# Four modulation columns reach DRAM through a TensorE transpose and one row store, instead of four column stores

### What does this kernel compute?

```python
m_lat = jnp.split(jax.nn.silu(c) @ w_ada[l] + b_ada[l], N_MOD, axis=-1)   # 9 vectors of 1024
h_lat = ffn_sublayer(h_lat, norm_pre[l, 0], norm_post[l, 0], m_lat[0], m_lat[1], m_lat[2],
                     ffn1_w_in[l], ffn1_w_out[l])
...
a_lat = modulate(rmsnorm(h_lat, norm_pre[l, 1]), m_lat[3], m_lat[4])
y_lat, y_ctx = token_mixing(a_lat, a_ctx, angles, p, not last)            # softmax heads | gated linear heads
h_lat = h_lat + m_lat[5][:, None, :] * rmsnorm(y_lat, norm_post[l, 1])
h_lat = ffn_sublayer(h_lat, norm_pre[l, 2], norm_post[l, 2], m_lat[6], m_lat[7], m_lat[8],
                     ffn2_w_in[l], ffn2_w_out[l])

def ffn_sublayer(x, g_pre, g_post, shift, scale, gate, w_in, w_out):
    h = modulate(rmsnorm(x, g_pre), shift, scale)          # modulate: h * (1 + scale) + shift
    a, b = jnp.split(h @ w_in, 2, axis=-1)
    y = (jax.nn.silu(a) * b) @ w_out
    return x + MACARON_WEIGHT * gate[:, None, :] * rmsnorm(y, g_post)
```

### What does the change do?

The four stores leave the stream. GpSimd later copies the columns side by side into a zeroed 128x128 tile, TensorE turns it in one transpose at a new step "rw" (after "kT", bank 6), ScalarE copies the 32 rows out of PSUM, and one DMA stores 32 rows of 512 bytes to `row_d`. SyncE issues that store after the load of `wq`, and reads the rows back where it did before. The new step takes a turn of bank 6, so all later steps on banks 6 and 7 change places.

```diff
-        row_d = nc.dram_tensor("row_d", [4, D], F32).ap()
+        row_d = nc.dram_tensor("row_d", [4 * DK, P], F32).ap()
...
+        row_cols = put("row_cols", [P, P], F32, at=kb(169) + 832)
+        row_turned = put("row_turned", [4 * DK, P], F32)
...
-            [("tm", 0), ("gT", 0), ("zo", 0), ("kT", 0), ("ld", 0), ...
+            [("tm", 0), ("gT", 0), ("zo", 0), ("kT", 0), ("rw", 0), ("ld", 0), ...
...
-            elif kind in ("z", "E", "S", "T", "kvs", "V", "qT", "pv", "o"):
+            elif kind in ("rw", "z", "E", "S", "T", "kvs", "V", "qT", "pv", "o"):
                 turn((kind, i), 6 + six % 2)
...
                 if kind == "rope":
                     sp.wait_ge(ada_mul, ADA_A + len(UNITS))
                     sp.dma_start(rope[:, :], rope_wa).then_inc(rope_in, 16)
-                    sp.wait_ge(gains_done, 4)
-                    for i, col in enumerate((gain_post[:, 1], gain_pre[:, 2], mods[:, 6], gain_post[:, 2])):
-                        sp.dma_start(row_d[i].rearrange("(k p) -> p k", p=P), col[:, :, 0],
-                                     allow_slow_non_contiguous=True).then_inc(row_out, 16)
...
+            freed(sp, ("rw", 0))
+            sp.dma_start(row_d, row_turned[:, :]).then_inc(row_out, 16)
...
             freed(sp, ("o", 0))
-            sp.wait_ge(row_out, 16 * 4)
+            sp.wait_ge(row_out, 16)
             for i, row in enumerate((rows[:, 0], rows[:, 1], rows[:, 2], row_last[:, :])):
-                sp.dma_start(row, row_d[i].partition_broadcast(P)).then_inc(rows_in, 16)
+                src = row_d[i * DK:(i + 1) * DK].rearrange("k p -> (k p)")
+                sp.dma_start(row, src.partition_broadcast(P)).then_inc(rows_in, 16)
...
+            def rw(_):                                   # TensorE
+                acc = claim(pe, ("rw", 0))
+                pe.wait_ge(row_set, 1)
+                pe.transpose(acc[:, 0:P], row_cols[:, :], ident).then_inc(b_full(("rw", 0)), 1)
...
+            def rw(_):                                   # ScalarE
+                src = full(act, ("rw", 0))
+                copy(row_turned[:, :], src[0:4 * DK, 0:P]).then_inc(b_free(("rw", 0)), 1)
...
             full(pool, ("og", 0))
+            link(pool, "pool", pool.memset(row_cols[:, :], 0.0))
+            pool.wait_ge(gains_done, 4)
+            for i, col in enumerate((gain_post[:, 1], gain_pre[:, 2], mods[:, 6], gain_post[:, 2])):
+                last = pool.tensor_copy(row_cols[:, i * DK:(i + 1) * DK], col[:, :, 0])
+            last.then_inc(row_set, 1)
             pool.memset(gla_zero[:, :], 0.0).then_inc(filled, 1)
```

More of the change, by code:

```diff
@@ L255, in build @@
         tmp = put("tmp", [P, D], F32, at=kb(4))
+        row_cols = put("row_cols", [P, P], F32, at=kb(169) + 832)
+        row_turned = put("row_turned", [4 * DK, P], F32)
+        assert plan["at"] <= kb(171)
         G_SLOTS = 4
@@ L1486, in build @@
         STEPS = (
-            [("tm", 0), ("gT", 0), ("zo", 0), ("kT", 0), ("ld", 0), ("ld", 1), ("tm", 1), ("lv", 0), ("ld", 2), ("G", 0),
+            [("tm", 0), ("gT", 0), ("zo", 0), ("kT", 0), ("rw", 0), ("ld", 0), ("ld", 1), ("tm", 1), ("lv", 0), ("ld", 2), ("G", 0),
              ("tm", 2), ("lv", 1), ("ld", 3), ("tm", 3), ("lv", 2), ("ld", 4)] +
@@ L1625, in build @@
                              "t2_mm", "u2_hi_s", "u2_lo_s", "y2_mm"))
-        stored, row_out, rows_in = sem("stored"), sem("row_out"), sem("rows_in")
+        stored, row_set, row_out, rows_in = sem("stored"), sem("row_set"), sem("row_out"), sem("rows_in")
         KS_LOADS, LOADS = 4, 20
@@ L2015, in second_tensor @@
             do = {"h": h, "kq": lambda x: kq(*x), "own": own_col, "y": lambda s: y_product(pe, s), "ps": lambda x: norm_sum(pe, n2, *x),
-                  "sum": lambda n: norm_total(pe, n2, n), "gT": gT, "kT": kT, "zo": zo_,
+                  "sum": lambda n: norm_total(pe, n2, n), "gT": gT, "kT": kT, "rw": rw, "zo": zo_,
                   "tm": tm, "tmv": lambda t: tm(t, ("gv",)), "tmk": lambda t: tm(t, ("gk",)),
@@ L2296, in skip @@
                 pass
-            do = {"gT": gT, "kT": kT, "zo": zo_, "tm": tm, "tmv": lambda t: tmv(t) if t != 8 else None,
+            do = {"gT": gT, "kT": kT, "rw": rw, "zo": zo_, "tm": tm, "tmv": lambda t: tmv(t) if t != 8 else None,
                   "tmk": lambda t: tm(t) if t == 8 else tmk(t),
```

### What did one profiled run look like?

How to read it: one execution, slowest core, us unless ns; L and a number is a source line. 1 busy time by engine, 2 the same in 40 slices (tenths; PEclk the granted TensorE clock), 3 DMA queues, 4 the chain that set the end, 5 groups by cost and what they waited for, 6 DMA issues and landing times.

```text
span 1350.0 us, 17118 instructions; the slowest of 8 cores (1328.5 to 1350.0 us)
## 1 busy us (share of the span) xinstructions
PE 1260.4 (93%) x6326; PEld 1033.1 (77%) x6326; DVE 917.2 (68%) x1360; ACT 545.0 (40%) x842; POOL 249.1 (18%) x358
## 2 busy tenths in 40 slices
PE   7799799999999999999999959999989999996996
PEld 2378688888888888888788847799678787575885
DVE  2867588878788887887766517887773343447884
ACT  3463222322222322323464316364562334346673
POOL 0035334434233333434100100000002100000000
PEclk9889899999999999999999989999999999997998
DMA  9523666766666676666797777476430000247891
GB/s 285 161 86 109 219 219 205 228 200 199 212 208 219 218 223 185 221 219 192 235 313 239 179 74 254 164 247 214 160 102 21 1 17 1 105 176 280 286 340 44
DMA packets 98101, 245.04 MB, mean 182 GB/s; under 512 B 15585, under 2 KB 29281, under 8 KB 95073
## 3 DMA queue, kind: packets, MB, share of 16 engines
q1 hardware_dynamic: 90274, 220.86, 51.5%
q0 software_dynamic: 7744, 23.08, 5.6%
HBM read 205.87 MB, written 38.03 MB: 181 GB/s over the span
## 4 chain that ended last, share of the span: by engine, by line
PE 65%; DVE 14%; DMA 12%; issue 5%; ACT 4%; SPq 0%; DVEq 0%; ACTq 0%
PE bank L61 19%; PE bank L63 18%; PE bank L62 18%; DMA ada_w<-in_w_ada 7%; DVE ada_w L356 2%; DVE u_f L980 2%; DMA yw_raw<-in_f_out 2%; PE bank L612 1%; DVE s_lo L717 1%; PE bank L1977 1%; DMA x<-in_x_t 1%; DMA yu_raw<-u_op 1%; PE bank L462 1%; DMA shift_w<-in_w_shift 1%; DVE v L994 1%
## 5 line engine op out<-in xcount | busy, mean ns | idle before, releaser
L61 PE MATMUL bank<-b_hi,s_hi 128*128 128x512 f32 x624 | 248.9, 399 | 9.1 <-DVE s_lo L717 5.2
L62 PE MATMUL bank<-b_lo,s_hi 128*128 128x512 f32 x624 | 244.6, 392 | 0.0
L63 PE MATMUL bank<-b_hi,s_lo 128*128 128x512 f32 x624 | 244.0, 391 | 0.0
L61 PEld LDWEIGHTS bank<-b_hi,s_hi 128*128 128x128 f32 x624 | 118.2, 189 | 35.1 <-DVE s_lo L717 5.6
L61 PE MATMUL bank<-yu_hi,yw_hi 128*128 128x512 f32 x308 | 122.0, 396 | 20.7 <-DVE yu_lo L1273 18.6
L63 PEld LDWEIGHTS bank<-b_hi,s_lo 128*128 128x128 f32 x624 | 117.9, 189 | 25.2
L62 PEld LDWEIGHTS bank<-b_lo,s_hi 128*128 128x128 f32 x624 | 118.2, 189 | 24.0 <-issue 1.7
L356 DVE CUSTOM_DVE_ANT_0 ada_w<-ada_w,cond_context 128x1024 f32<-128x1024 f32 x80 | 100.8, 1260 | 40.4 <-DMA ada_w<-in_w_ada 40.0
L63 PE MATMUL bank<-yu_hi,yw_lo 128*128 128x512 f32 x308 | 121.1, 393 | 0.0
L62 PE MATMUL bank<-yu_lo,yw_hi 128*128 128x512 f32 x308 | 120.8, 392 | 0.0
L61 PE MATMUL bank<-bc_hi,s_hi 128*128 128x256 f32 x352 | 103.7, 295 | 10.7 <-DVE v L999 5.9
(11 more groups left out here) (323 smaller groups left out, 2763.5 us busy)
## 6 DMA issues: line engine op xcount, KB each, us to landing
ada_w<-in_w_ada SPq DMA_DIRECT2D x80, 512.0 KB, 4.4
w_raw<-in_f_in SPq DMA_DIRECT2D x44, 512.0 KB, 6.2
g_raw<-in_f_in SPq DMA_DIRECT2D x11, 2048.0 KB, 13.5
yu_raw<-u_op SPq DMA_DIRECT2D x77, 256.0 KB, 4.4
w2s<-in_f_out POOLq DMA_DIRECT2D x88, 128.0 KB, 4.4
w_s<-w2s POOLq DMA_DIRECT2D x44, 256.0 KB, 3.3
u_op<-v SPq DMA_DIRECT2D x44, 256.0 KB, 4.9
yw_raw<-w_s SPq DMA_DIRECT2D x44, 256.0 KB, 3.5
```

The costliest lines, as they stand in the source:

```text
L61: pe.matmul(acc, w[0], x[0], start=start, stop=False)
L62: pe.matmul(acc, w[0], x[1], start=False, stop=False)
L63: return pe.matmul(acc, w[1], x[0], start=False, stop=stop)
```

### How long did it take before?

| what | value |
|---|---|
| measured time, median of 3 | 1347.22 us (1346.32 to 1352.5) |
| profiled execution, slowest core (core 1) | 1350.0 us |
| spans of cores 0 to 7, us | 1338.4, 1350.0, 1331.2, 1348.5, 1346.2, 1332.2, 1328.5, 1345.8 |
| busy on core 1 | TensorE 93%, VectorE 68%, ScalarE 40%, GpSimd 18% |
| DMA packets under 512 B on core 1, whole span | 15585 of 98101 |
| the four column stores on core 1, issue | 778.2 to 791.5 us |
| the same, time to landing | 4.0 KB each; 16.4 to 24.0 us |
| first issue of a column store, cores 0 to 7 | 763.2, 778.2, 761.8, 773.7, 775.1, 761.2, 760.6, 768.7 us |
| a `yw_raw` load, median to landing, 750 to 780 us | 4.3 us |
| TensorE busy between 780 and 820 us (of 40), cores 0 to 7 | 28.88, 23.45, 30.49, 25.34, 27.94, 30.42, 31.46, 25.14 us |
| granted clock on core 1, 800 to 820 us; 820 to 860 us | 0.66; 1.00 |
| ScalarE copy of `gk` (128x256) out of PSUM, at 1019.0 us | 0.366 us |
| GpSimd's wait for `mask_raw` near 1010 us | 4.3 us |

### Did it help?

New time over old: 0.9861, so faster.

The changed kernel took 1331.93 us (median of 4 runs, 1327.59 to 1335.41) beside 1349.86 us for the kernel before in the same rounds: a ratio of 0.9861, 95% interval 0.9831 to 0.989, so about 1.4% faster. The profiled execution after is 1328.4 us long on core 1, again the slowest, where it was 1350.0 us; the cores span 1317.8 to 1328.4 us.

A forecast was written before the change was run, and what follows sets the result against it. TensorE was taken to bound the stretch as long as the weight stream keeps up. For core 1, 1347.2 - 16.5 - 2 + 0.5 = 1329 us, given as 1330 us, range 1323 to 1340.

The forecast's parts named there:

- TensorE bounds the stretch: Around the column stores, TensorE is full up to 780 us and from 820 us; between, core 1 loses 16.55 us of 40.
- The slow clock after the gap: After starving, TensorE on core 1 resumes at a clock of 0.60 to 0.72, costing some 2 us more.
- The early cores: Cores other than the long 1, 3, 4 and 7: predicted to lose 8.5 to 11.1 us in the same 40 us.
- The load that starved ahead of the core's own stores: Stream load issued at 766.01 us, taking 20.45 us; blamed on four other cores' packets in the shared path, expected to go.
- SyncE is held while it issues them: At the column stores, issuing one holds SyncE 9.09 us, and the next stream load takes 6.37 us to issue.
- The added work: GpSimd copies and fill, one transpose, one ScalarE copy and one store of 32 rows near 1020 us: 0.5 us in all.
- the attention held up by 20 us or more: Strongest opposing case: new TensorE step and exchanged banks 6 and 7 delay the latency-bound linear attention, for 1350 us; no separate chance.
- The milder miss: The burst with `rope` starves the stream even without column stores, leaving half the gap: 1339 us; no separate chance given.

### Why was the prediction right?

The forecast was 1330 us, range 1323 to 1340; measured were 1331.93 us, beside 1349.86 us for the kernel before. The main cause: the four column stores, 4,096 packets of 4 bytes, keep the DMA path of a core, and that of its neighbour, from moving the stream of weights that TensorE works on. The stretch around them, from the issue of the fourth `ks_raw` load just ahead of them to the first decay product of the linear attention, took 246.0 us in the mean of the cores before and 230.4 us after. With the four stores put back alone into the changed kernel it took 251.4 us, and the time was that of the kernel before on the same chip, 1357.95 beside 1359.95 us, one run each.

The forecast took 18 us off the time before, by what core 1 would win, and the slowest core won 17.9 us. That the two agree to 0.1 us is in part luck: in the four runs after the change cores 1, 5, 2 and 1 were the slowest, not core 1 alone, and the gains in the stretch went from 12.0 us on one core to 19.1 us on core 1.

- *TensorE bounds the stretch, starves 16.55 us of 40 on core 1, and that is won.* Right. After the change TensorE was busy in all of the 40 us from 780 to 820 us on every core. The stretch got 19.1 us shorter on core 1 and 15.6 us in the mean.
- *The slow clock after the gap costs 2 us more.* Right in size on core 1: 19.1 us won in the stretch less 16.55 us of missing work is 2.5 us, and 7.26 us busy at a clock of 0.72 come to 2.0 us. The granted clock there had been 0.66 of the full 2.4 GHz between 800 and 820 us, after an idle TensorE, and was 1.00 after the change.
- *The early cores lose 8.5 to 11.1 us.* Under-sized. They won 12.0 to 15.3 us. These figures left out the clock, which on those cores was 0.83 to 0.96 in parts of 780 to 830 us: by my estimate, busy time times the clock that was missing, 2.4 to 3.8 us. The last 1.0 to 1.8 us stay open; TensorE was fully busy from 755 to 780 us and from 820 to 850 us. It did not move the sum, which went by core 1, and in the profiled execution core 1 was the slowest after the change too.
- *The load that starved ahead of the core's own stores was held by those of four other cores in the shared path.* Right that other cores' stores do it, but it is one neighbour, not four cores; for core 1 it was core 0, which had begun at 763.2 us. Where the same stores were moved to a later place, a load of core 7 took 9.79 us to land from 981.65 us on, 17 us before its own stores, while core 6, and three others, issued theirs from about 977 to 986 us. With one column store put back into the changed kernel, the rate of a core's loads dips twice, together with that of one other core: cores 0 and 1 from 770 and about 783 us, cores 2 and 3 from 780.5 and 794 us, cores 4 and 5 from about 768 and 783 us, cores 6 and 7 from 765.5 and 779 us. The Trainium skill's page "HBM Reference", section "Specifications (TRN2)", has the two cores of a pair share one domain of HBM, and the pairs of this trace agree; the runs don't tell whether the packets meet in the memory or on the way to it.
- *SyncE is held while it issues them (9.09 us for one).* I named that beside the packets as if it shared the blame. It is a consequence: with GpSimd issuing the same four stores in place of SyncE, the ratio to the kernel before was 1.001.
- *The added work costs 0.5 us.* Right in size: fill and four copies took 0.204 + 4 x 0.19 = 0.96 us on GpSimd, ahead of a wait of 4.1 us; transpose 0.27 us, copy 0.25 us. The attention, from the first decay product to the first read of `row_d`, took 154.2 us in the mean where it had taken 154.0 us, so the exchanged banks 6 and 7 cost nothing either: the attention held up by 20 us or more, for 1350 us, did not happen.
- *The milder miss, that the burst with `rope` starves the stream alone, for 1339 us.* It fell with the trace after: `rope` is loaded in the same place, and the stretch is 230.0 to 231.2 us on every core.

The profiles of the two kernels differ by 21.6 us on core 1, more than the stores cost there. 3.4 us of it had been gained before the first column store would have been issued; whoever reads the gain off the two spans alone takes that for the change.

### What carries over to other kernels?

A store of a few KB costs by the form of its packets, not by its bytes: before one goes into a stream, look whether its innermost dimension is contiguous. The section "Rules for kernel authors" of the Trainium skill's page "DMA: Bandwidth & Descriptors" says that a strided last dimension becomes one descriptor per element; the trace agrees, with 4144 fewer packets under 512 B after the change. The transpose that makes rows of such columns took 0.27 us of TensorE and about 1 us of an idle engine. If it can't be had, a later place saves most of the loss (a stretch of 231.7 us where the changed kernel took 230.4 and the kernel before 246.0), though the ratio of times, 0.9888, was not clear of 1; and issuing the stores from another engine saves nothing. And the cost is not proportional: one column store put back cost 1.2 us, two 6.0 us and four 21.0 us. By an estimate made after these runs, the ring of four slots has 10.9 us of work ahead less 4.1 us for a load to land, 6.8 us to spare; it hides the first column and passes on most of what comes after, twice over because the neighbour's stores strike too.

### What did the hardware show that was not expected?

- With four column stores put back, the stores of one core took its neighbour's loads from some 240 GB/s to 20 to 70 GB/s for as long as they drained; its own took them to 0 to 7 GB/s. With one column the two didn't differ that way: core 1 fell to 18 to 42 GB/s while its own store drained and to 4 to 12 GB/s while that of core 0 did.
- Four stores of 128 packets of 32 bytes landed in 3.5 to 3.9 us and cost nothing, where column stores of the same 4 KB in 1,024 packets took 15.8 to 24.0 us to land on core 1 of the kernel before. The section "Specifications" of the Trainium skill's page "DMA: Bandwidth & Descriptors" puts the smallest transfer at full rate at 512 B, with a read-modify-write below it; 32 bytes lie below that too, so by these runs being under it is not by itself what hurts. Whether it is the number of packets, their 4 bytes, or that neighbouring ones write into the same line of memory was not tried.
- The cost of the same four column stores was 15.6 us of the stretch in the kernel before and 21.0 us put back into the changed one, on another chip or at another time. The dips were shorter in the kernel before, 18 us at most where they went up to 21 us with the stores put back. Why was not settled; the kernel before has no trace from the chip of that run.
